# Token-tile loading, gate-stage order and epilogue engine split of a hybrid decoder layer

## The chip, the cores and the metric

One Trainium2 chip, all eight cores. Each core runs the same program on its own half of one of four sequences, and no core talks to another. The metric is the device time of the slowest core in microseconds (us), as a median over runs.

## The reference

One decoder layer on x of shape (4, 4096, 2048). An input projection feeds two head groups: gated linear attention (GLA) with four heads and a low-rank forget gate, and sliding-window attention (SWA) with 16 query heads, two key/value heads and a window of 128. Their outputs are concatenated and projected, then come a residual with layer norm and a squared-ReLU MLP with the same residual form.

```python
proj = jnp.einsum('bsd,de->bse', x, w_in[l])
q_g, k_g, v_g, g_g, gk_lo, q_s, k_s, v_s = jnp.split(proj, pts, axis=-1)
gk = jax.nn.log_sigmoid(gk_lo @ w_gk2[l] + b_gk[l]) / GATE_TAU   # forget gate, log
gla_out = gla_mixer(q_g, k_g, v_g, gk, g_g, gla_norm_w[l])
swa_out = swa_mixer(q_s, k_s, v_s, swa_sinks[l])
mix = jnp.concatenate([gla_out, swa_out], axis=-1) @ w_out[l]
x = layer_norm(ALPHA * x + mix, ln1_g[l], ln1_b[l])
hdn = jnp.square(jax.nn.relu(x @ w_up[l]))
x = layer_norm(ALPHA * x + hdn @ w_down[l], ln2_g[l], ln2_b[l])
```

## The kernel before

A core owns 2048 tokens and works in four passes of 1024 tokens (`do_pass`, from L358). Passes one and two run over the 2048 tokens ahead of its own (`x_prev`) and only build the recurrent state of GLA and the last key/value block of SWA (`full` is false). Passes three and four run over its own tokens (`x_own`) and do the whole layer. Every pass starts with a barrier over all engines (L100): each engine waits for the last operation of every other one, and for every DMA issued so far.

The head of a pass has two stages. **xT** (L362 to L375): eight tiles of 128 tokens are loaded by DMA from the POOL queue, which casts f32 to bf16 on the way, into two buffers `xtok` in region C. TensorE transposes each tile in 16 steps into two PSUM banks; ScalarE copies one bank (`g8 == 0`) and VectorE the other into `xT`. The load of tile t waits until the transposes of tile t-2 have read the buffer. **misc** (L390 to L432): with one weight block of 400 columns, the SWA keys and values (full passes; of the last 128 tokens alone in pass two) and the 16-column gate projection are made for both halves of 512 tokens; then, for four heads and two halves, a matmul, `Exp`, `Ln` on ScalarE and a running sum (`tensor_tensor_scan`, L427) on VectorE make the cumulative gate `c_f`. `negcC` (L430) needs all eight sums; the first GLA projection's operand `kdT` needs `negcC`.

Weights go through a ring of two buffers: `load_w` (L322) issues the next block on the POOL queue whenever one is taken, so POOL's order is the order of the calls. The misc block of a pass is already under way when the pass starts, and the call for it, after the eight tiles, issues the first GLA block. In pass one that call issues both.

After the GLA heads, SWA, output projection and MLP, a full pass ends in an epilogue (L716 to L746): for each of eight token tiles TensorE transposes the result back in four groups of 512 columns; each group is copied from PSUM into `z2` (two buffers) by VectorE (even groups) or ScalarE (odd), and `bn_stats` runs on VectorE after each copy. Then `bn_aggr` on VectorE, `Ln` and `Exp` on ScalarE, a small product (L739) on VectorE, the normalisation as one `Identity` over 2048 columns on ScalarE, a multiply by `g2bc` (L743) and an addition of `b2bc` (L744) on VectorE, and the store from SP's queue. POOL does no arithmetic anywhere in this kernel.

Of the kernel before, what the change touches and what calls it, by code (L numbers as in the profile page):

```python
# [169 lines left out]
def build_program():  # L170
# [17 lines left out]
    masks = din("masks", [128, 4 * 512])  # L188
    scanpat = din("scanpat", [128, NT])
# [10 lines left out]
    with es:  # L200
# [10 lines left out]
        masks_b = sb("masks_b", [128, 4, 512], BF16)  # L211
        pat_f = sb("pat_f", [128, NT], F32)
# [18 lines left out]
        stream_names = ["w0", "w1", "xtok0", "xtok1", "z0", "z1", "z2", "z3", "z4", "z5", "ost0", "ost1", "constp", "consts", "bc2"]  # L231
# [19 lines left out]
        xtok = [RC[:, 16384 + i * 2048: 16384 + (i + 1) * 2048] for i in range(2)]  # L251
# [11 lines left out]
        def record(P, wplan):  # L263
            T = P.t
            wlog = []
            bank_ctr = [0]
# [91 lines left out]
            def do_pass(xsrc, pi, full, first_own):  # L358
# [3 lines left out]
                for t in range(8):  # L362
                    sl = t % 2
                    dma("pool", f"xtok{sl}", xtok[sl].rearrange("p (a b) -> p a b", a=2),
                        xsrc[tok0 + t * 128: tok0 + (t + 1) * 128, :].rearrange("p (a b) -> p a b", a=2),
                        [], [T("xtok", sl)])
                    for g8 in range(2):
                        bk, bt = next_bank()
                        bkb = bk[:, :].bitcast(BF16)
                        for j in range(8):  # L370
                            dc = g8 * 8 + j
                            tr(bkb[:, j * 128:(j + 1) * 128], xtok[sl][:, dc * 128:(dc + 1) * 128], ident_b[:],
                               [T("xtok", sl)] + CONST, [bt])
# [18 lines left out]
                if full:  # L392
                    for g in range(2):
                        for half in range(2):
# [3 lines left out]
                    for tq in range(2):  # L398
                        bk, bt = next_bank()
                        for j in range(4):  # L400
                            t = tq * 4 + j
                            proj_tm(wv, wt, 256, 128, t, bk[:, j * 128:(j + 1) * 128], bt)
                        cp("dve", vs[:, 1 + tq * 4: 5 + tq * 4, :], bk[:, :].rearrange("p (t e) -> p t e", t=4), [bt], [T("vs", 1 + tq)])
                elif pi == 1:
                    for g in range(2):
                        bk, bt = next_bank()
                        for kc in range(16):
                            mm(bk[:, 0:128], wv[:, kc, g * 128:(g + 1) * 128], xT[:, kc, 896:1024], kc == 0, kc == 15,
                               [wt, T("xT", 0, 7), T("xT", 1, 7)], [bt])
                        cp("act", ksT[:, g, 1024:1152], bk[:, 0:128], [bt], [T("ksT", g, 1)])  # L410
                    bk, bt = next_bank()
                    proj_tm(wv, wt, 256, 128, 7, bk[:, 0:128], bt)
                    cp("dve", vs[:, 8, :], bk[:, 0:128], [bt], [T("vs", 2)])
                for half in range(2):
# [3 lines left out]
                for h in range(4):  # L418
                    for half in range(2):
# [6 lines left out]
                        P.add("dve", lambda hh, o=c_f[:, h, half * 512:(half + 1) * 512], d0=pat_f[:, half * 512:(half + 1) * 512], d1=tmpf[tf]:  # L426
                              hh.tensor_tensor_scan(o, d0, d1, 0.0, ALU.mult, ALU.add), [T("tmpf", tf)] + CONST, [T("c", h, half)])  # L427
                call = [T("c", h, half) for h in range(4) for half in range(2)]
# [115 lines left out]
                def swa_blocks(g):  # L544
# [3 lines left out]
                    def st1(b):  # L548
                        half = b // 4
                        pts = {}  # L550
                        for p in range(2):
                            for kb in range(2):
# [7 lines left out]
                                mm(bk[:, :], ident_b[:], masks_b[:, mi, :], False, True, CONST, [bt])  # L560
# [159 lines left out]
                for t in range(8):  # L720
# [23 lines left out]
                    tt("dve", ostage[os_], z2, b2bc, ALU.add, z2l + [T("g2bc")], [T("ost", os_)])  # L744
# [8 lines left out]
            return wlog  # L753

        plan = record(Prog(), None)
        P = Prog()
        record(P, plan)
# [5 lines left out]
def host_layout(x, w_in, w_gk2, b_gk, gla_norm_w, swa_sinks, w_out, ln1_g, ln1_b, w_up, w_down, ln2_g, ln2_b):  # L763
# [24 lines left out]
    scanpat = np.ones((128, NT), f)  # L788
# [17 lines left out]
    for c in range(8):  # L806
        b, half = c // 2, c % 2
        m = dict(common)
        m["x_own"] = np.ascontiguousarray(xs[b, half * NTOK:(half + 1) * NTOK])
        m["x_prev"] = np.ascontiguousarray(xs[b, 0:NTOK]) if half == 1 else np.zeros((NTOK, D), f)  # L810
        prev0 = prev if half == 1 else np.full((128, 128), NEG, f)
        m["masks"] = np.ascontiguousarray(np.concatenate(
            [np.tile(causal, (1, 4)), np.tile(cur, (1, 4)), np.tile(prev, (1, 4)), np.tile(prev0, (1, 4))], axis=1))
        in_maps.append(m)
# [16 lines left out]
```

How the kernel before makes its waits and increments, by code:

```python
        def run(h, e):  # L148
            for op in self.ops[e]:
                for d in op.waits:
                    sem = sems_stream[d.stream] if d.stream is not None else sems_eng[d.eng]
                    h.wait_ge(sem, d.sval)
                if op.fn is None:
                    if op.signal:
                        h.nop().then_inc(sems_eng[e], 1)
                    continue
                ins = op.fn(h)
                if op.stream is not None:
                    ins.then_inc(sems_stream[op.stream], 16)
                elif op.signal:
                    ins.then_inc(sems_eng[e], 1)
```

## Time and profile before

| | us |
|---|---|
| median of three runs | 3852.5 |
| lowest and highest | 3848.55, 4181.36 |
| the profiled execution | 3860.75 |
| its span on the slowest core (core 6) | 3859.4 |
| spans of the eight cores | 3794.3 to 3859.4 |
| TensorE busy | 3099.2 |
| VectorE busy | 1202.7 |
| ScalarE busy | 781.8 |
| POOL busy | 166.3 |

The span runs from the first to the last instruction of a core. Busy times of the engines overlap, so they don't add up to it. The highest of the three runs belongs to a disturbed execution.

### The profile page before, as it was taken

The page shows a single profiled execution, that of the slowest core. Times are in us where ns is not written, and L with a number is a line of the kernel's source. Part 1 is how long each engine was busy: PE and PEld are TensorE (multiplying, and loading weights), DVE is VectorE, ACT ScalarE, POOL GpSimd, SP SyncE. Part 2 cuts the span into 40 slices and gives each one's busy share as a digit, 9 for nine tenths or more (in the row PEclk, how much of TensorE's full clock was granted, in tenths as well). Part 3 has the DMA queues.
Part 4 walks back from the last instruction along what each step waited for, and adds up shares of the span by engine and source line. Part 5 has one row for each costly group of instructions (what it writes and reads, how often), then busy time and mean ns, then how long its engine had stood idle before and what let it go on. Part 6 is the DMA issues. An engine that isn't in the chain of part 4 may idle for free.

```text
span 3859.4 us, 42830 instructions; the slowest of 8 cores (3794.3 to 3859.4 us)
## 1 busy us (share of the span) xinstructions
PE 3099.2 (80%) x16034; PEld 1611.0 (42%) x16272; DVE 1202.7 (31%) x1713; ACT 781.8 (20%) x1600; POOL 166.3 (4%) x183
## 2 busy tenths in 40 slices
PE   3858587876769999999992587876779999999991
PEld 1536365423334444444441365423334444444441
DVE  1222222272212222232246222272212222323246
ACT  1332233330341000000002233331340000000002
POOL 0000000000000000000000000000000000000000
PEclk9969699988889999999995799978889999999995
DMA  6343533409524445534452533409434444554342
GB/s 100 58 77 51 77 50 50 66 1 163 99 44 66 72 71 79 85 57 73 75 87 87 88 50 50 66 2 185 75 51 62 73 77 77 83 82 59 62 77 87
DMA packets 242858, 279.08 MB, mean 72 GB/s; under 512 B 4048, under 2 KB 233696, under 8 KB 238048
## 3 DMA queue, kind: packets, MB, share of 16 engines
q0 software_dynamic: 236608, 237.83, 40.9%
q1 hardware_dynamic: 6048, 38.51, 2.7%
q8 instruction: 133, 2.18, 0.2%
q14 instruction: 69, 0.57, 0.1%
HBM read 497.36 MB, written 16.78 MB: 133 GB/s over the span
## 4 chain that ended last, share of the span: by engine, by line
PE 68%; DMA 13%; DVE 8%; ACT 6%; issue 5%; DVEq 0%; ACTq 0%; POOL 0%; POOLq 0%; SPq 0%
PE ps L281 66%; DMA wring<-w_up 5%; DMA wring<-w_out 3%; ACT regA L294 3%; PE ps L284 2%; ACT regC L294 2%; DVE regA L584 2%; DVE regA L297 1%; DMA regC<-x_own 1%; DMA regC<-x_prev 1%; DVE regC L297 1%; DVE regA L427 1%; DVE bnst L730 1%; DMA regC<-ln2row 1%; DVE regC L309 1%
## 5 line engine op out<-in xcount | busy, mean ns | idle before, releaser
L281 PE MATMUL ps<-regC,wring 128*128 128x512 bf16 (+2 forms) x5542 | 1249.3, 384 | 18.3 <-DMA wring<-w_in 9.9
L281 PE MATMUL ps<-regB,wring 128*128 128x512 bf16 x4014 | 901.3, 385 | 73.6 <-DMA wring<-w_up 43.7
L281 PEld LDWEIGHTS ps<-regC,wring 128*128 128x128 bf16 (+1 forms) x5664 | 559.0, 99 | 683.9 <-issue 49.6
L281 PEld LDWEIGHTS ps<-regB,wring 128*128 128x128 bf16 x4096 | 404.6, 99 | 570.1 <-issue 102.0
L297 DVE TENSOR_TENSOR regA<-regA,ps 128x512 f32<-128x512 f32 x512 | 352.0, 688 | 521.5 <-PE ps L281 521.5
L297 DVE TENSOR_TENSOR regC<-regC 128x512 bf16<-128x512 f32 (+1 forms) x288 | 250.5, 870 | 837.4 <-ACT regC L294 824.5
L294 ACT ACTIVATE regC<-ps 128x512 f32<-128x512 f32 x256 | 152.8, 597 | 1463.7 <-PE ps L281 1463.7
L281 PE MATMUL ps<-wring,regC 128*128 128x256 bf16 (+1 forms) x3344 | 359.8, 268 | 0.0
L281 PEld LDWEIGHTS ps<-wring,regC 128*128 128x128 bf16 x3344 | 315.5, 98 | 35.4
L281 PE MATMUL ps<-wring,regB 128*128 128x512 bf16 x1000 | 234.4, 395 | 68.6 <-DMA wring<-w_out 48.3
L284 PE MATMUL ps<-ident_b,regC 128*128 128x128 bf16 x640 | 68.1, 291 | 178.3 <-DMA regC<-x_own 91.5
L281 PEld LDWEIGHTS ps<-wring,regB 128*128 128x128 bf16 x1024 | 103.1, 101 | 200.1 <-issue 91.2
L284 PEld LDWEIGHTS ps<-ident_b,regC 128*128 128x128 bf16 x640 | 59.9, 134 | 187.6 <-issue 185.7
L284 PE MATMUL ps<-ident_f,regC 128*128 128x128 f32 x256 | 57.7, 420 | 96.3 <-ACT regC L294 96.3
L294 ACT ACTIVATE small<-small 128x1 f32<-128x1 f32 x192 | 40.0, 208 | 458.5 <-DVE small L648 310.5
L294 ACT ACTIVATE regA<-ps 128x512 bf16<-128x512 f32 (+1 forms) x160 | 95.5, 597 | 166.9 <-PE ps L281 163.6
L284 PE MATMUL ps<-ident_f,regA 128*128 128x128 f32 x256 | 49.2, 365 | 96.3 <-DVE regC L309 94.0
L307 ACT COPY regC<-ps 128x1024 bf16<-128x1024 bf16 (+1 forms) x64 | 49.4, 794 | 358.5 <-PE ps L284 358.5
L281 PE MATMUL ps<-regA 128*128 128x256 bf16 (+1 forms) x256 | 62.5, 265 | 63.5 <-DVE regA L297 61.2
L312 POOL DMA_DIRECT2D wring<-w_down x64 | 56.0, 874 | 1273.1 <-PE ps L281 1273.1
L303 DVE SCALAR_TENSOR_TENSOR regC<-regC,ps 128x512 f32<-128x512 f32 x64 | 44.0, 687 | 208.9 <-PE ps L281 178.3
L584 DVE RECIPROCAL regA<-regA 128x512 f32<-128x512 f32 x32 | 107.3, 3352 | 3.7 <-DVE regA L297 0.5
(75 smaller groups left out, 1410.9 us busy)
## 6 DMA issues: line engine op xcount, KB each, us to landing
wring<-w_up POOLq DMA_DIRECT2D x32, 2048.0 KB, 15.4
wring<-w_down POOLq DMA_DIRECT2D x64, 1024.0 KB, 8.5
wring<-w_in POOLq DMA_DIRECT2D x24, 1536.0 KB, 12.5
wring<-w_out POOLq DMA_DIRECT2D x16, 2048.0 KB, 17.6
regC<-x_own SPq DMA_DIRECT2D x16, 1024.0 KB, 12.4
y<-regC SPq DMA_DIRECT2D x16, 1024.0 KB, 3.9
regC<-x_prev POOLq DMA_DIRECT2D x16, 512.0 KB, 6.8
regC<-x_own POOLq DMA_DIRECT2D x16, 512.0 KB, 6.3
```

Of the source, the lines that this page charges most:

```text
L281: P.add("pe", lambda h: h.matmul(out, lhsT=lhsT, rhs=rhs, start=start, stop=stop), reads, writes)
L284: P.add("pe", lambda h: h.transpose(out, in_, ident), reads, writes)
L294: P.add("act", lambda h: h.activation(out, in_, func, **kw), reads, writes)
L297: P.add(eng, lambda h: h.tensor_tensor(out, in0, in1, op), reads, writes)
L303: P.add("dve", lambda h: h.scalar_tensor_tensor(out, in0, scalar, in1, op0, op1), reads, writes)
L307: P.add("act", lambda h: h.copy(out, in_), reads, writes)
L309: P.add(eng, lambda h: h.tensor_copy(out, in_), reads, writes)
L312: P.add(q, lambda h: h.dma_start(out=out, in_=in_), reads, writes, stream=stream)
L427: hh.tensor_tensor_scan(o, d0, d1, 0.0, ALU.mult, ALU.add), [T("tmpf", tf)] + CONST, [T("c", h, half)])
L584: P.add("dve", lambda hh, o=swtmp[sw]: hh.reciprocal(o, o), [T("swtmp", sw)], [T("swtmp", sw)])
L730: P.add("dve", lambda hh, o=bnst[:, zb, q, :], i=z2[:, q * 512:(q + 1) * 512]: hh.bn_stats(o, i), [T("z2", zb, q)], [T("bnst", zb)])
```

## The change

The xT stage gets four tile buffers instead of two. Two of them (`xtokp`) are memory of their own, so the first two tiles of the next pass are loaded while the present one runs; the other two stay in region C, which other stages use, so they are filled only after the barrier. A tile's call issues loads up to three tiles ahead of it. The misc stage is cut by halves of 512 tokens: four tiles are transposed, misc of half 0 is done, the other four are transposed, misc of half 1 is done. The scan pattern and the four masks shrink to what is not repeated (512 columns and 128 columns each); the mask matmul of SWA reads its mask with a step of zero over four heads. In the epilogue all four copies from PSUM go to ScalarE and the addition of `b2bc` goes to POOL.

```diff
-    masks = din("masks", [128, 4 * 512])
-    scanpat = din("scanpat", [128, NT])
+    masks = din("masks", [128, 4 * 128])
+    scanpat = din("scanpat", [128, 512])
+        xtokp = sb("xtokp", [128, 2, 2048], BF16)
-        xtok = [RC[:, 16384 + i * 2048: 16384 + (i + 1) * 2048] for i in range(2)]
+        xtok = [xtokp[:, 0, :], xtokp[:, 1, :], RC[:, 16384:18432], RC[:, 18432:20480]]
-                for t in range(8):
-                    sl = t % 2
-                    dma("pool", f"xtok{sl}", ...)
+                def x_tile(t):
+                    j = len(xlog)
+                    xlog.append(xsrc[tok0 + t * 128: tok0 + (t + 1) * 128, :])
+                    if xplan is None:
+                        want = j + 1
+                    else:
+                        want = min(len(xplan), j + 4)
+                    while xissued[0] < want:
+                        jj = xissued[0]
+                        if jj // 8 != j // 8 and jj % 8 >= 2:
+                            break
+                        src_rows = xlog[jj] if xplan is None else xplan[jj]
+                        dma("pool", f"xtok{jj % 4}", ...)
+                        xissued[0] += 1
+                    sl = j % 4
                     for g8 in range(2):
...
+                for t in range(4):
+                    x_tile(t)
                 wv, wt = load_w(w_in_v[:, :, 0:400], 16, 400)
+                def misc_half(half):
...
+                    for h in range(4):
                         mm(bk[:, :], wgk2_b[:, h * 128:(h + 1) * 128], gkloT[:, half * 512:(half + 1) * 512], ...)
                         tf = (h * 2 + half) % 4
                         act(tmpf[tf], bk[:, :], AF.Exp, ...)
                         act(tmpf[tf], tmpf[tf], AF.Ln, ...)
...
+                misc_half(0)
+                for t in range(4, 8):
+                    x_tile(t)
+                misc_half(1)
...
-                                mm(bk[:, :], ident_b[:], masks_b[:, mi, :], False, True, CONST, [bt])
+                                mm(bk[:, :], ident_b[:], masks_b[:, mi, :].unsqueeze(1).to_broadcast([128, 4, 128]), False, True, CONST, [bt])
...
-                        cp("act" if q % 2 else "dve", z2[:, q * 512:(q + 1) * 512], bk[:, :], [bt], [T("z2", zb, q)])
+                        cp("act", z2[:, q * 512:(q + 1) * 512], bk[:, :], [bt], [T("z2", zb, q)])
...
-                    tt("dve", ostage[os_], z2, b2bc, ALU.add, z2l + [T("g2bc")], [T("ost", os_)])
+                    tt("pool", ostage[os_], z2, b2bc, ALU.add, z2l + [T("g2bc")], [T("ost", os_)])
```

## Rows read from the trace of the kernel before

**Rows 1.** The page: the span, and TensorE's busy time.

```profile
span 3859.4 us, 42830 instructions; the slowest of 8 cores (3794.3 to 3859.4 us)
PE 3099.2 (80%) x16034; PEld 1611.0 (42%) x16272; DVE 1202.7 (31%) x1713; ACT 781.8 (20%) x1600; POOL 166.3 (4%) x183
```

**Rows 2.** Windows, four heads: length, busy PE, PEld, DVE, ACT, POOL, clock, DMA, GB/s.

```profile
28.40:90.60 62.20, 26.27 (x168) 17.11 (x170) 6.05 (x9) 11.03 (x13) 7.71 (x11) 1.00 0.81 119
214.60:268.10 53.50, 28.30 (x216) 20.84 (x218) 6.33 (x10) 11.56 (x15) 6.58 (x10) 0.60 0.67 109
392.00:463.90 71.90, 46.28 (x358) 30.53 (x362) 7.48 (x11) 13.37 (x18) 6.57 (x10) 0.70 0.52 81
2130.40:2197.60 67.20, 46.47 (x358) 30.53 (x362) 7.40 (x11) 13.37 (x17) 6.53 (x10) 0.71 0.54 87
```

**Rows 3.** Timeline (start, length, [idle]), pass three's head; DMA rate, 40 slices, 390 to 432.

```profile
392.02 1.09 POOL L312 DMA_DIRECT2D regC<-x_own  x2 [37.70 <-SPq L155]
398.48 1.86 PE L284 MATMUL ps<-ident_b,regC 128*128 128x128 bf16 x16 [15.75 <-DMA regC<-x_own]
400.96 1.86 PE L284 MATMUL ps<-ident_b,regC 128*128 128x128 bf16 x16 [0.62 <-DMA regC<-x_own]
402.93 0.69 DVE L309 COPY regC<-ps 128x1024 bf16<-128x1024 bf16 x1 [1.79 <-PE ps L284]
431.83 15.28 PE L281 MATMUL ps<-regC,wring 128*128 128x512 bf16 x62 [0.22 <-issue]
GB/s 0 0 0 0 70 156 215 203 203 152 0 0 59 66 195 191 207 226 70 0 0 59 144 215 164 160 203 55 0 43 62 215 199 109 156 148 121 135 108 124
```

**Rows 4.** Timeline of pass one: first weight loads, first projection.

```profile
59.96 2.33 POOL L312 DMA_DIRECT2D wring<-w_in  x2
78.64 9.37 PE L281 MATMUL ps<-regC,wring 128*16 128x512 bf16 x32 [9.86 <-DMA wring<-w_in]
```

**Rows 5.** DMA issues (KB, us to landing); then the first x load.

```profile
masks_b<-masks POOLq DMA_DIRECT2D x1, 512.0 KB, 7.9
negb<-b_gk SPq DMA_DIRECT2D x1, 2.0 KB, 5.6
...
28.42 1.08 POOL L312 DMA_DIRECT2D regC<-x_prev  x2 [14.47 <-ACT sinkexp L294]
```

**Rows 6.** Timeline around the end of pass three's misc stage.

```profile
461.84 0.67 ACT L294 ACTIVATE regA<-ps,negb 128x512 f32<-128x512 f32 x1
463.33 10.30 DVE L427 TENSOR_TENSOR_SCAN regA<-pat_f,regA 128x512 f32<-128x512 f32 x8 [8.21 <-ACT regA L294]
463.90 3.40 PE L281 MATMUL ps<-regC,wring 128*128 128x512 bf16 x15 [0.16 <-issue]
477.60 0.58 PE L284 MATMUL ps<-ident_b,regA 128*128 128x128 bf16 x4 [10.30 <-DVE regA L297]
```

**Rows 7.** Timeline, last epilogue: one token tile, start of the next.

```profile
3786.63 2.29 DVE L297 TENSOR_TENSOR regC<-regC 128x2048 f32<-128x2048 f32 x1 [2.29 <-ACT regC L294]
3789.09 2.29 DVE L297 TENSOR_TENSOR regC<-regC 128x2048 f32<-128x2048 f32 x1 [0.17 <-DVE regC L297]
3791.30 0.68 DVE L309 COPY regC<-ps 128x512 f32<-128x512 f32 x1
3792.09 1.49 DVE L730 BATCH_NORM_STATS2 bnst<-regC 128x6 f32<-128x512 f32 x2
3794.27 1.49 DVE L730 BATCH_NORM_STATS2 bnst<-regC 128x6 f32<-128x512 f32 x2
3796.82 0.16 DVE L303 SCALAR_TENSOR_TENSOR small<-small 128x1 f32<-128x1 f32 x1 [0.69 <-ACT small L294]
3799.08 1.05 ACT L307 COPY regC<-ps 128x512 f32<-128x512 f32 x2
3799.27 2.29 DVE L297 TENSOR_TENSOR regC<-regC 128x2048 f32<-128x2048 f32 x1 [2.29 <-ACT regC L294]
```

**Rows 8.** The page, costliest groups (busy, mean ns): VectorE's reciprocal.

```profile
L584 DVE RECIPROCAL regA<-regA 128x512 f32<-128x512 f32 x32 | 107.3, 3352 | 3.7 <-DVE regA L297 0.5
```

More of the change, by code:

```diff
@@ L261, in build_program, with record @@
         acc = f32v(RA, 0, 16384).rearrange("p (k t) -> p k t", k=16)
-        def record(P, wplan):
+        def record(P, wplan, xplan):
             T = P.t
             wlog = []
+            xlog = []
+            xissued = [0]
             bank_ctr = [0]
@@ L369, in do_pass @@
                         bkb = bk[:, :].bitcast(BF16)
-                        for j in range(8):
-                            dc = g8 * 8 + j
-                            tr(bkb[:, j * 128:(j + 1) * 128], xtok[sl][:, dc * 128:(dc + 1) * 128], ident_b[:],
+                        for jx in range(8):
+                            dc = g8 * 8 + jx
+                            tr(bkb[:, jx * 128:(jx + 1) * 128], xtok[sl][:, dc * 128:(dc + 1) * 128], ident_b[:],
                                [T("xtok", sl)] + CONST, [bt])
@@ L391, in do_pass @@
                 wv, wt = load_w(w_in_v[:, :, 0:400], 16, 400)
-                if full:
-                    for g in range(2):
-                        for half in range(2):
+                def misc_half(half):
+                    if full:
+                        for g in range(2):
                             bk, bt = next_bank()
@@ L397, in do_pass @@
                             cp("act", ksT[:, g, 128 + half * 512: 128 + (half + 1) * 512], bk[:, :], [bt], [T("ksT", g, half)])
-                    for tq in range(2):
                         bk, bt = next_bank()
                         for j in range(4):
-                            t = tq * 4 + j
+                            t = half * 4 + j
                             proj_tm(wv, wt, 256, 128, t, bk[:, j * 128:(j + 1) * 128], bt)
-                        cp("dve", vs[:, 1 + tq * 4: 5 + tq * 4, :], bk[:, :].rearrange("p (t e) -> p t e", t=4), [bt], [T("vs", 1 + tq)])
-                elif pi == 1:
-                    for g in range(2):
-                        bk, bt = next_bank()
[L407 to L414, printed above, removed]
+                        cp("dve", vs[:, 1 + half * 4: 5 + half * 4, :], bk[:, :].rearrange("p (t e) -> p t e", t=4), [bt], [T("vs", 1 + half)])
+                    elif pi == 1 and half == 1:
+                        for g in range(2):
+                            bk, bt = next_bank()
+                            for kc in range(16):
+                                mm(bk[:, 0:128], wv[:, kc, g * 128:(g + 1) * 128], xT[:, kc, 896:1024], kc == 0, kc == 15,
+                                   [wt, T("xT", 0, 7), T("xT", 1, 7)], [bt])
+                            cp("act", ksT[:, g, 1024:1152], bk[:, 0:128], [bt], [T("ksT", g, 1)])
+                        bk, bt = next_bank()
+                        proj_tm(wv, wt, 256, 128, 7, bk[:, 0:128], bt)
+                        cp("dve", vs[:, 8, :], bk[:, 0:128], [bt], [T("vs", 2)])
                     bk, bt = next_bank()
@@ L417, in do_pass @@
                     cp("act", gkloT[:, half * 512:(half + 1) * 512], bk[0:16, :], [bt], [T("gklo", half)])
-                for h in range(4):
-                    for half in range(2):
+                    for h in range(4):
                         bk, bt = next_bank()
@@ L425, in do_pass @@
                         act(tmpf[tf], tmpf[tf], AF.Ln, [T("tmpf", tf)], [T("tmpf", tf)], bias=1.0)
-                        P.add("dve", lambda hh, o=c_f[:, h, half * 512:(half + 1) * 512], d0=pat_f[:, half * 512:(half + 1) * 512], d1=tmpf[tf]:
+                        P.add("dve", lambda hh, o=c_f[:, h, half * 512:(half + 1) * 512], d0=pat_f[:, :], d1=tmpf[tf]:
                               hh.tensor_tensor_scan(o, d0, d1, 0.0, ALU.mult, ALU.add), [T("tmpf", tf)] + CONST, [T("c", h, half)])
+                misc_half(0)
+                P.label = f"{int(full)}{pi}:xT"
+                for t in range(4, 8):
+                    x_tile(t)
+                P.label = f"{int(full)}{pi}:misc"
+                misc_half(1)
                 call = [T("c", h, half) for h in range(4) for half in range(2)]
@@ L811, in host_layout @@
         prev0 = prev if half == 1 else np.full((128, 128), NEG, f)
-        m["masks"] = np.ascontiguousarray(np.concatenate(
-            [np.tile(causal, (1, 4)), np.tile(cur, (1, 4)), np.tile(prev, (1, 4)), np.tile(prev0, (1, 4))], axis=1))
+        m["masks"] = np.ascontiguousarray(np.concatenate([causal, cur, prev, prev0], axis=1))
         in_maps.append(m)
```

19 lines of the change are left out of this document (9 added, 10 removed).

## The prediction

> **What bounds the kernel now.** I read the page first, then windows and timelines of the stages that the diff touches. TensorE is busy 3099.2 of 3859.4 us [rows 1]; the change removes none of its matmuls, so all that can be won lies where TensorE waits: the four pass heads and the two epilogues.
>
> *The heads.* From the first x load to the first GLA projection they last 62.2, 53.5, 71.9 and 67.2 us, 254.8 in all, of which TensorE is busy 147 [rows 2]. In pass three the first load is issued at 392.02, the first transposes start at 398.48 and the second tile's at 400.96; misc starts only at 431.83 and the GLA projection at 463.90 [rows 3, 6]: 39.8 us of transposing eight tiles, where one takes TensorE 1.86, then 32.1 of misc. The DMA rate is a comb, six to eight slices of about a microsecond near 200 GB/s, then a gap down to 0 [rows 3]: with two buffers the next pair of loads waits for transposes. In pass one the two weight blocks are issued at 59.96, behind all x tiles, and the gate projection waits for its block until 78.64 [rows 4].
>
> *Behind each head.* The GLA projection's first matmuls end at 467.3, but TensorE then idles 10.30 us until 477.60: eight scans, 10.30 us in a chain with Exp and Ln that starts at 461.84, must end first [rows 6].
>
> *The epilogues.* A tile takes 12.64 us, from one multiply at 3786.63 to the next at 3799.27, and VectorE sets it: two passes over 2048 columns, two copies, four statistics, then a wait for ScalarE [rows 7].
>
> **The change, part by part.** *Constants.* Masks fall from 512 to 128 KB and the pattern by half. The load of `negb`, only 2 KB, took 5.6 us while the mask load of 7.9 was under way [rows 5], and it stands in the chain ahead of the first barrier, so the first x load at 28.42 moves up by something between 0 and those 5.6 plus the pattern's share; I take 4.
>
> *x tiles, passes two to four.* Take 0 at the barrier's release (392.02 in pass three). Tiles 0 and 1 lie in memory; tiles 2 and 3 are issued where 0 and 1 were, so they land as those did, and tile 3's transposes run from 8.9 to 10.8, its copy to 11.6 [rows 3]. Then misc of half 0 runs where formerly tiles were awaited. POOL's order now matters: tile 6 waits for tile 2's transposes (8.3), then comes the first GLA block, and only behind it tile 7, since `load_w` now stands between the halves. A tile of 512 KB at 210 GB/s takes 2.5 us; a block of 1.5 MB at 130, the rate at the end of that row, takes 12 [rows 3]. Data of tiles 2 to 6 flow from 2.9 to 15.4, the block to 27.4, tile 7 to 29.9; landing lags by 1.8, so tile 7 is there at 31.7. The loads for the next pass come after it and ahead of nothing that is awaited.
>
> *Full heads.* Half of misc is 16.0, so half 0 is done at 27.6, the Exp-Ln-scan chain of half 0 at about 33 (first Exp 1 us before that end, four steps at 10.30/8, and 0.4 because a half now turns over two `tmpf` buffers instead of four). Here is a new wait: ScalarE's copies of tiles 4 to 7 queue behind that chain and end at about 37. Half 1 takes 16.0 plus about 1.2 for a second start of the projections (62 matmuls in 15.28 against 15 in 3.40 [rows 3, 6]): with the copies' latency it ends at 55. Gain: 71.9 - 55 = 17 in pass three, 67.2 - 55 = 12 in pass four.
>
> *Pass two.* Its misc is 53.5 - 39.8 = 13.7; half 0 is only the gate projection, done at about 18, and half 1 waits for tile 7: 31.7, transposes and copies to 34.5, 10.5 of misc: 45. Gain 8.5.
>
> *Pass one.* Weight blocks now go out behind tile 6 instead of behind tile 7. Seven tiles flow to about 20.5, the misc block for 12 more and lands at 35; then the GLA block, then tile 7 at 47; half 1 ends at 57 against 62.2. Gain 5.
>
> *The chain.* Behind each head four scans are left instead of eight: half of 10.30, less 0.4, is 4.7 us off TensorE's idle time, four times: 19.
>
> Heads together: 4 + 17 + 12 + 8.5 + 5 + 19 = 65.
>
> *Epilogue, VectorE.* Gone from the period are 2.46 (3786.63 to 3789.09), 0.79 and 0.69 for the copies: 12.64 - 3.94 = 8.70. ScalarE's four copies at 1.05 for two start at 3799.08 and end inside the multiply that starts at 3799.27 [rows 7]: hidden. The first tile's multiply waits for the norm's rows as before, so seven periods count: 27.6 per epilogue.
>
> *Epilogue, POOL.* No row shows an addition on POOL. From below it costs what VectorE pays, 2.29; from above, at the pace of the slowest full-width operation, the reciprocal's 3352 ns for 512 columns, four times that, 13.4 [rows 7, 8]. I take 4.6, twice the lower, since that row is the same operation. It is hidden while it ends before ScalarE refills the buffer, which is 3799.08 - 3788.92 - 3.94 = 6.2 after the multiply's end. Only the last tile's addition lies bare: 4.6 - 2.46 = 2.1 more. So 25.5 per epilogue, 51 in both.
>
> The Trainium skill (GPSIMD Engine Reference, section 3.1) speaks against this edit: it gives 4497 ns for this very addition on GpSimd against 2293 on VectorE. The trace agrees on the second with 2.29; by the first figure the sum would be the same.
>
> *The mask matmul* keeps its size; at worst its 128 uses take one more matmul time of 0.23 each, 29 us; I take 0, as it streams as many columns.
>
> Sum: 65 + 51 = 116. The profiled execution took 3860.75, so 3745; the median of the runs lies 8 lower at 3852.5, and there it gives **3736**.
>
> **Rivals.** *A, the addition gets in VectorE's way.* The small product at L739 comes 4.0 us after the multiply (four statistics, 2.98, and 1.06). If VectorE can't run it while POOL adds, it starts after an addition of 4.6; the period becomes 4.6 + 0.1 + 2.45 + 2.29 = 9.44, an epilogue gains 20, the sum is 105 and the time 3747; with an addition of 7 it is 65 and 3787. For it: both engines work on the same buffers at once, which nothing in this kernel did; against it: no row.
>
> The Trainium skill (SBUF — State Buffer, "Who interferes with whom") has such a rule: a VectorE instruction with two SBUF inputs and a GpSimd instruction that reads SBUF shut each other out for a whole instruction. That product has two SBUF inputs; no row of before can bear it out.
>
> *B, the heads gain half.* If tile 7 comes later still behind the weight block, or copies behind the gate chain hold more than the 4 us I count, the heads give 30 to 40 instead of 65: 3761 to 3771, and 3776 with A. For it: blocks issued at 59.96 took until 78.64 [rows 4].
>
> *C, slower.* As A, but with an addition near the upper bound: each tile takes the addition plus 4.84. From 11.2 us on the two epilogues lose all that the heads gain; at 13.4 they lose 100 and the time is 3887. For slower by over 2% it would need 16.
>
> *D, the change does not do what it says*: tiles issued early are not there, or striding masks slow SWA by the 29 us: 3765 to 3800.
>
> **How the numbers follow.** About 2% (77 us) is what a measurement here tells from no change, that is 3775. My forecast has a chance of 0.55 (own range 3715 to 3755), A 0.23, B 0.13, C 0.04, D 0.05. Faster by over 2%: 0.55, 0.20 of A, 0.05 of B: 0.80. Within: 0.03 of A, 0.08 of B, 0.01 of C, 0.05 of D: 0.17. Slower: 0.03 of C. The range goes from 3705 (tile 7 not held up by the block, an addition of 2.3, copies well hidden) to 3785 (A with a slow addition, or B).
>
> **What would show it.** Right: heads of about 57, 45, 55 and 55 us; TensorE's idle time ahead of the `kdT` transposes near 5.6; tiles in the epilogue every 8.7 (A: 9.4), with the addition between 2.3 and 6.2. The head steps are wrong if TensorE does not wait for ScalarE's copies of tiles 4 to 7 in full passes, or in passes one and two for tile 7 behind the weight block. The whole is wrong if the SWA stage or the MLP changes its length, or if the epilogue's period goes over 12.64.

## The result and the profile after

The changed kernel takes 0.979 of the time of the kernel before (95% interval 0.9769 to 0.9812): at 3852 us that is 81 us won, where the prediction had 116. The prediction gave a chance of 0.80 to a gain of over 2%; 2.1% was measured, and the interval, 1.9 to 2.3%, lies on both sides of that mark. The profiled execution took 3769.09 us against 3860.75. Times here and below are those of undisturbed runs; the kernels called e2, e4 and, on one half of the chip, e5 were disturbed when they were profiled, and of them only the lengths of stages are used.

The page of the changed kernel, its span and TensorE's busy time, answers to [rows 1]:

```profile
span 3767.3 us, 43116 instructions; the slowest of 8 cores (3720.4 to 3767.3 us)
PE 3104.8 (82%) x16272; PEld 1600.4 (42%) x16272; DVE 1152.0 (31%) x1665; ACT 797.8 (21%) x1632; POOL 238.6 (6%) x199
```

TensorE's work is what it was, POOL has 72 us more and VectorE 51 less. The windows of the four heads answer to [rows 2] (length, then busy PE, PEld, DVE, ACT, POOL, granted clock, DMA share, GB/s):

```profile
24.03:86.79 62.76, 25.02 (x168) 14.38 (x169) 10.04 (x12) 14.37 (x19) 8.83 (x13) 0.95 0.94 135
209.75:257.28 47.53, 26.71 (x211) 18.25 (x210) 10.43 (x13) 15.01 (x21) 6.60 (x10) 0.67 0.82 122
379.81:438.95 59.14, 45.36 (x360) 27.50 (x357) 11.42 (x14) 16.73 (x23) 6.59 (x10) 0.79 0.65 98
2084.50:2139.13 54.63, 43.35 (x359) 26.51 (x357) 11.43 (x14) 16.73 (x23) 5.58 (x8) 0.85 0.49 87
```

Forecast were 57, 45, 55 and 55. Pass one gained nothing. The last epilogue, one token tile and the start of the next, answers to [rows 7] (start, length, what ran, and in brackets the idle time before it and what ended that):

```profile
3737.16 2.29 DVE L300 TENSOR_TENSOR regC<-regC 128x2048 f32<-128x2048 f32 x1 [2.29 <-ACT regC L297]
3739.37 3.08 DVE L752 BATCH_NORM_STATS2 bnst<-regC 128x6 f32<-128x512 f32 x4
3739.72 4.50 POOL L300 TENSOR_TENSOR regC<-regC 128x2048 f32<-128x2048 f32 x1 [4.87 <-DVE regC L300]
3742.55 0.26 DVE L755 BATCH_NORM_AGGREGATE small<-bnst 128x2 f32<-128x24 f32 x1
3743.51 0.72 DVE L306 SCALAR_TENSOR_TENSOR small<-small 128x1 f32<-128x1 f32 x1 [0.69 <-ACT small L297]
3746.52 2.29 DVE L300 TENSOR_TENSOR regC<-regC 128x2048 f32<-128x2048 f32 x1 [2.29 <-ACT regC L297]
```

The period is 9.36 us, where 12.64 was and 8.70 was forecast. The small product, 0.16 us before [rows 7], now takes 0.72, and its end at 3744.23 is that of POOL's addition, 3739.72 + 4.50 = 3744.22.

The slowest core is another one in every execution, so stages are compared below by their means over the eight cores of the profiled execution (us; a head runs from the first x load after the barrier to the first GLA projection, a chain from there to the `kdT` transposes, the long stages are SWA, output projection and MLP):

```
                    before    after     won   forecast
start to first load   28.2     24.4     3.8      4
head of pass one      59.7     63.0    -3.3      5
head of pass two      52.3     46.9     5.4      8.5
head of pass three    69.1     57.3    11.8     17
head of pass four     66.3     56.5     9.8     12
four chains           54.9     40.3    14.6     19
GLA, passes 1 and 2  223.2    225.9    -2.7      0
long stages, 3 and 4 3060.1   3052.4    7.7      0
two epilogues        218.2    176.4    41.8     51
span                3831.8   3742.8    89.0    116
```

The 7.7 of the long stages are not claimed for the change: from core to core one such stage varies between 1514 and 1552 us in the kernel before. Without them 81 are left.

What ended the waits in the heads is in the timelines. Pass one (its first x load is at 24.03):

```profile
40.65 2.33 POOL L315 DMA_DIRECT2D wring<-w_in  x2
43.49 0.56 POOL L315 DMA_DIRECT2D regC<-x_prev  x1 [0.51 <-PE ps L287]
62.11 5.87 PE L284 MATMUL ps<-regC,wring 128*16 128x512 bf16 x16 [19.17 <-issue]
74.75 3.74 ACT L310 COPY regC<-ps 128x1024 bf16<-128x1024 bf16 x4
75.09 1.05 PE L287 MATMUL ps<-ident_b,regC 128*128 128x128 bf16 x16 [2.50 <-ACT regA L297]
79.15 5.88 PE L284 MATMUL ps<-regC,wring 128*16 128x512 bf16 x16 [3.00 <-DVE regC L312]
```

The weight blocks go out at 40.65 instead of 59.96 [rows 4] and the gate projection runs at 62.11 instead of 78.64, 16.5 us earlier; but half 1 still waits until 79.15. Two things end just ahead of that. ScalarE copies the four tiles only from 74.75, behind the gate chain of half 0 (the `Exp`, `Ln` and scans of its four heads). And tile 7, issued at 43.49 behind both weight blocks, lands 31.4 us later at 74.85, and its transposes start at 75.09; on all eight cores they start 0.24 us after it has landed. The bracket of that row names ScalarE, whose `Ln` ends at 74.85 as well. e6 and e4 below take the two apart. Pass two (first load 209.75): tile 7, issued 2.3 us behind the GLA block, is transposed 21.6 us after its issue:

```profile
220.78 1.17 POOL L315 DMA_DIRECT2D wring<-w_in  x1 [0.47 <-DMA regC<-x_prev]
223.07 0.54 POOL L315 DMA_DIRECT2D regC<-x_prev  x1 [1.12 <-PE ps L287]
244.63 1.87 PE L287 MATMUL ps<-ident_b,regC 128*128 128x128 bf16 x16 [11.14 <-DMA regC<-x_prev]
```

Pass three (first load 379.81), which answers to [rows 3, 6]:

```profile
390.89 1.86 PE L287 MATMUL ps<-ident_b,regC 128*128 128x128 bf16 x16 [2.26 <-DMA regC<-x_own]
393.70 9.07 PE L284 MATMUL ps<-regC,wring 128*128 128x512 bf16 x32 [0.94 <-DVE regC L312]
416.62 3.74 ACT L310 COPY regC<-ps 128x1024 bf16<-128x1024 bf16 x4
420.97 9.09 PE L284 MATMUL ps<-regC,wring 128*128 128x512 bf16 x32 [4.22 <-DVE regC L312]
438.46 0.69 ACT L297 ACTIVATE regA<-ps,negb 128x512 f32<-128x512 f32 x1 [0.61 <-PE ps L284]
438.95 3.63 PE L284 MATMUL ps<-regC,wring 128*128 128x512 bf16 x16
449.46 0.58 PE L287 MATMUL ps<-ident_b,regA 128*128 128x128 bf16 x4 [6.89 <-DVE regA L300]
```

Tile 3 is transposed 11.1 us after the first load, half 1 waits 4.22 for the copies, and TensorE idles 6.89 us ahead of the `kdT` transposes where it idled 10.30.

### The profile page after: what moved, and what is told of

The parts are those of the page before. It is cut to its first block, busy times and chain, and to the rows that moved or that the text cites. A ratio compares the mean times of both kernels' runs of the same rounds, so it can differ in the third digit from the quotient of the medians.

```text
span 3767.3 us, 43116 instructions; the slowest of 8 cores (3720.4 to 3767.3 us)
## 1 busy us (share of the span) xinstructions
PE 3104.8 (82%) x16272; PEld 1600.4 (42%) x16272; DVE 1152.0 (31%) x1665; ACT 797.8 (21%) x1632; POOL 238.6 (6%) x199
## 4 chain that ended last, share of the span: by engine, by line
PE 70%; DMA 12%; DVE 7%; ACT 6%; issue 5%; POOL 0%; DVEq 0%; ACTq 0%; POOLq 0%; SPq 0%
PE ps L284 68%; DMA wring<-w_up 5%; DMA wring<-w_out 3%; ACT regA L297 3%; DVE regA L606 2%; DVE regA L300 2%; PE ps L287 1%; DMA regC<-x_prev 1%; DVE bnst L752 1%; ACT regC L297 1%; DMA regC<-ln2row 1%; DVE regA L442 1%; DMA wring<-w_in 1%; DMA regC<-x_own 0%; DVE S_f L306 0%
## 5 line engine op out<-in xcount | busy, mean ns | idle before, releaser
L284 PE MATMUL ps<-regC,wring 128*128 128x512 bf16 (+2 forms) x5664 | 1275.9, 387 | 34.4 <-issue 19.2
L300 DVE TENSOR_TENSOR regC<-regC 128x512 bf16<-128x512 f32 (+1 forms) x272 | 213.9, 787 | 839.1 <-ACT regC L297 828.3
L310 ACT COPY regC<-ps 128x512 f32<-128x512 f32 (+1 forms) x96 | 63.7, 731 | 284.6 <-PE ps L287 284.6
L297 ACT ACTIVATE small<-small 128x1 f32<-128x1 f32 x192 | 40.1, 209 | 381.0 <-DVE small L670 211.0
L297 ACT ACTIVATE regA<-ps,lnpa 128x128 f32<-128x128 f32 x256 | 91.3, 497 | 22.2 <-PE ps L287 22.2
L287 PEld LDWEIGHTS ps<-ident_f,regC 128*128 128x128 f32 x256 | 51.9, 224 | 102.2 <-issue 102.2
## 6 DMA issues: line engine op xcount, KB each, us to landing
wring<-w_up POOLq DMA_DIRECT2D x32, 2048.0 KB, 17.9
regC<-x_own SPq DMA_DIRECT2D x16, 1024.0 KB, 11.6
```

What stands on the lines that cost most here:

```text
L284: P.add("pe", lambda h: h.matmul(out, lhsT=lhsT, rhs=rhs, start=start, stop=stop), reads, writes)
L287: P.add("pe", lambda h: h.transpose(out, in_, ident), reads, writes)
L297: P.add("act", lambda h: h.activation(out, in_, func, **kw), reads, writes)
L300: P.add(eng, lambda h: h.tensor_tensor(out, in0, in1, op), reads, writes)
L310: P.add("act", lambda h: h.copy(out, in_), reads, writes)
```

## The experiments

**Theories.** T1: the epilogues lost 9 us of the forecast because VectorE's small product is shut out while POOL adds. T1': POOL's addition is itself too slow and its buffer comes free late. T2: the heads fell short by three queues: tile 7 behind the weight block, copies behind the gate chain, the weight block behind x tiles. T2': the four buffers themselves brought less, and the order of work has no part in it. The times of e3, e6 to e9 and e11 are of one run each; what an edit is worth is read from the lengths of stages, as means over the cores.

**e1, the changed kernel with the epilogue of before.**

```diff
-cp("act", z2[:, q * 512:(q + 1) * 512], ...)
+cp("act" if q % 2 else "dve", z2[:, q * 512:(q + 1) * 512], ...)
-tt("pool", ostage[os_], z2, b2bc, ALU.add, ...)
+tt("dve", ostage[os_], z2, b2bc, ALU.add, ...)
```

> Changed kernel with the epilogue of before (copies alternate between ScalarE and VectorE, the addition on VectorE): the pass heads alone. If heads and epilogue are worth what the two traces show and do not touch each other, the tile period in the epilogue is 12.64 us again, the four heads last about 63, 47.5, 59 and 55 us as in the changed kernel, and the time falls by 45 to 50 us against before (ratio 0.987 to 0.988). If the heads are worth the 65 of the prediction and something else in the changed kernel takes it back: ratio 0.983.

Measured: 3810.16 us in the middle of three runs, a ratio of 0.9876 (0.978 to 0.9971). The 48 us that this stands for can't be told, at this interval, from the 39 that the table gives to the start, heads, chains and GLA stages, nor from the 65 of the prediction. The lengths tell more: the epilogues have their 108.8 and 109.0 us again and the heads are those of the changed kernel within 0.8 us.

**e2, the kernel before with the new epilogue** (the same four lines the other way round).

> Kernel of before with the new epilogue alone (all four copies on ScalarE, the addition on POOL). Theory that POOL's addition blocks the small product at L739: period 9.4 us per tile, the product 0.7 us instead of 0.16, 21 us less in each epilogue, 42 in all, ratio 0.989. The forecast of 51 without blocking: period 8.7, ratio 0.987. Heads unchanged at 62, 53.5, 72 and 67 us.

Measured: epilogues of 88.5 and 88.1 us, 20.4 and 21.2 less than before; heads within 1.4 us of those before. By these lengths the two halves of the change don't touch each other.

**e3, POOL's addition left out** (the output lacks `b2bc`).

```diff
-tt("dve", z2, z2, g2bc, ALU.mult, ...)
-tt("pool", ostage[os_], z2, b2bc, ALU.add, ...)
+tt("dve", ostage[os_], z2, g2bc, ALU.mult, ...)
```

> Changed kernel without the addition of b2bc: VectorE's multiply by g2bc writes the store's buffer, POOL does nothing in the epilogue; the output lacks the bias of the last norm. If the small product waits for POOL's read of the same memory, its duration goes from 0.73 back to 0.16 us and the tile period from 9.37 to about 8.7 (seven periods, 4.7 us, and the last addition of 4.5 less per epilogue: some 9 us each). If the longer period comes from the four copies on ScalarE, it stays at 9.4 and only the last addition goes.

Measured (timeline of the last epilogue, VectorE alone):

```profile
3701.04 2.29 DVE L300 TENSOR_TENSOR regC<-regC 128x2048 f32<-128x2048 f32 x1 [2.36 <-ACT regC L297]
3707.38 0.16 DVE L306 SCALAR_TENSOR_TENSOR small<-small 128x1 f32<-128x1 f32 x1 [0.69 <-ACT small L297]
3709.91 2.29 DVE L300 TENSOR_TENSOR regC<-regC 128x2048 f32<-128x2048 f32 x1 [2.36 <-ACT regC L297]
```

The product takes 0.16 again and the period is 8.87. An epilogue takes 80.4 instead of 88.2: 7 x 0.5 from the periods and 4.5 from the last tile's bare addition make 8.0, for 7.8 measured. The addition costs something beside its own engine.

**e5, the product with one tensor operand.** POOL adds as in the changed kernel; the product of mean and reciprocal deviation takes the second as a scalar for each partition.

```diff
-stt(nm, mv[:, 0:1], -1.0, rs, ALU.mult, ALU.mult, ...)
+ts("dve", nm, mv[:, 0:1], rs, -1.0, ALU.mult, ALU.mult, ...)
```

> Changed kernel; the small product at L761 (-mean times rs) is made by tensor_scalar, with the mean as its only streamed input and rs as a per-partition scalar, instead of scalar_tensor_tensor with two streamed inputs in SBUF. If two streamed inputs are what waits for POOL's addition, the product falls from 0.73 to about 0.2 us and the tile period from 9.37 to 8.8, some 4 us less per epilogue (88 becomes 84). If any VectorE instruction that reads this memory waits, nothing changes.

Measured (timeline of the last epilogue):

```profile
3713.86 2.29 DVE L300 TENSOR_TENSOR regC<-regC 128x2048 f32<-128x2048 f32 x1 [5.09 <-DMA regC<-ln2row]
3716.42 4.49 POOL L300 TENSOR_TENSOR regC<-regC 128x2048 f32<-128x2048 f32 x1 [46.36 <-DVE regC L300]
3720.20 0.21 DVE L303 TENSOR_SCALAR small<-small 128x1 f32<-128x1 f32 x1 [0.70 <-ACT small L297]
3722.71 2.29 DVE L300 TENSOR_TENSOR regC<-regC 128x2048 f32<-128x2048 f32 x1 [2.29 <-ACT regC L297]
```

The product starts at 3720.20 and is done in 0.21 while POOL is still adding (until 3720.91). The period is 8.85 and an epilogue 84.8. This settles T1 against T1': the addition takes as long as before, the buffer comes free as before, only the form of one 128x1 instruction differs, and the 0.5 us of each period are back.

**e4, tile 7 of pass two issued ahead of the GLA block.**

```diff
+if xplan is not None:
+    x_fetch(len(xlog), len(xlog) + 4)      # issues tiles up to three ahead
 wv, wt = load_w(w_in_v[:, :, 0:400], 16, 400)
```

> Changed kernel with one order on POOL's queue swapped: the load of tile 7 is issued ahead of the first GLA weight block instead of behind it. If tile 7 queues behind that block, TensorE's wait of 11 us for it in pass two goes and that head falls from 47.5 to about 38 us; pass one gets its misc block one tile later, 63 becomes 65; the heads of passes three and four stay at 59 and 55, since there the copies behind the gate chain end last. If the tile is late for another reason (bandwidth), pass two stays at 47.

Measured: the head of pass two 39.2 us instead of 46.9; pass one 65.6 instead of 63.0, where a tile more stands ahead of the block that is awaited. So 7.7 us of pass two hang on that one place in POOL's queue. In pass one tile 7 now lands 29.1 us after the first load instead of 51.7, and half 1 starts only at 57.9, behind ScalarE's copies: they alone are enough to hold it.

**e7, e4 and pass one's weight block issued ahead of its x tiles.**

```diff
-        if i == 0:
-            issue_w(0, wplan[0])           # in load_w
...
+if wplan is not None and not wlog:
+    issue_w(0, wplan[0])                   # behind the first barrier
```

> Tile 7 ahead of the first GLA block, and in pass one the misc block ahead of all x tiles. If pass one waits for the misc block, which lands 38 us after the first load, its head falls from 63 to about 50 us; the tiles come 12 us later, which that saves many times over. If it waits for bandwidth as such, since the same bytes have to come, the head stays above 58. Pass two as in the run with tile 7 first: 39.

Measured: heads of 55.7 and 39.0. Windows of passes one and two (columns as above):

```profile
25.14:82.44 57.30, 26.23 (x169) 14.62 (x169) 10.04 (x12) 14.38 (x19) 7.63 (x12) 0.94 1.01 148
205.59:245.55 39.96, 27.43 (x212) 18.33 (x210) 10.33 (x13) 14.91 (x21) 6.60 (x10) 0.70 0.99 145
```

Pass one misses the expected 50 by 6: the first x tile now waits behind the block, 19 us (issued at 25.14, transposed at 44.44; the block went out at 23.95). The DMA engines are full in both windows; whichever load is put first, the other is late.

**e6, the tiles' copies ahead of the gate chain.** The chain becomes a function of its own, called after the next half's transposes.

```diff
 misc_half(0)
 for t in range(4, 8):
     x_tile(t)
+gate_chain(0)
 misc_half(1)
+gate_chain(1)
```

> Changed kernel with tiles 4 to 7 transposed and copied ahead of the Exp-Ln-scan chain of half 0, not behind it. If ScalarE's copies behind that chain are what holds half 1 in full passes, TensorE's wait of 4.2 us before half 1 goes and the heads of passes three and four fall by 4 to 5 us, pass one's by about 5; pass two, which waits for tile 7's load, stays at 47. If the copies are not the limit, all heads stay within 1 us.

Measured: 50.7 and 48.2 us for the heads of passes three and four, 6.6 and 8.3 less, where 4 to 5 were expected. Timeline of pass three, whose first load is at 381.36:

```profile
411.76 2.84 ACT L310 COPY regC<-ps 128x1024 bf16<-128x1024 bf16 x3
416.67 7.07 PE L284 MATMUL ps<-regC,wring 128*128 128x512 bf16 x32
```

Half 1 starts 35.3 us after the first load (41.2 in the changed kernel) and without a wait; and its first 32 matmuls take 7.07 us instead of 9.09. That is the part that I had not expected.

The other half of the expectation failed: pass one's head, forecast 5 us shorter, is 63.7 for 63.0 before, and pass two's 47.7 for 46.9. Timeline of pass one, whose first load is at 23.82:

```profile
76.01 1.87 PE L287 MATMUL ps<-ident_b,regC 128*128 128x128 bf16 x16 [6.55 <-DMA regC<-x_prev]
79.62 6.36 PE L284 MATMUL ps<-regC,wring 128*16 128x512 bf16 x16
```

With the copies out of the way TensorE waits 6.55 us for tile 7's load, and half 1 starts 55.9 us after the first load (55.4 in the changed kernel). So tile 7 alone is also enough to hold pass one; e4 and e6 each remove one of two waits that end together.

**e8, four buffers and no interleaving**: all eight tiles, then misc, as in the kernel before.

```diff
-for t in range(4):
+for t in range(8):
     x_tile(t)
...
-for t in range(4, 8):
-    x_tile(t)
 misc_half(1)
```

> Changed kernel with all eight tiles transposed ahead of misc, four buffers and the loads across passes kept: prefetch without interleaving. If the interleaving is what fills TensorE's wait for tiles, the heads of passes three and four grow towards 62 us. By a count from the traces it is not: six tiles stream in about 20 us, the last is copied at 23, and misc of 32 follows: 55 in passes three and four (57 in the changed kernel), 37 to 39 in pass two (47), about 56 in pass one (63), and the chain behind each head stays near 10.

Measured: heads of 61.0, 39.5, 57.5 and 53.0, 211.0 together where the changed kernel has 223.7; 3749.09 us. Pass one was expected at 56 and misses it by 5. The interleaving as it is ordered costs 12 us, 7.4 of them in pass two, where tile 7 no longer stands behind the GLA block; the gain of the heads is that of the buffers. T2' is right in this much, that this order brings nothing. e6's order alone only draws level with e8 (210.3 together); an order that is worth having is e9's below, with 190.4.

**e9, e4, e6 and e5 together.**

> The changed kernel with three of the single edits together: tile 7 of pass two is issued ahead of the GLA weight block, the transposes of the second half stand ahead of the gate chain of the first, and the small product takes its scalar as a per-partition scalar. If the three gains are independent they add: the head of pass two some 47 to 39 us, the heads of passes three and four 57 to 50 and 48, pass one 63 to 65, the epilogues 88 to 85 each, about 27 us in all, 3740 to 3745. If they stand for the same wait (the second half of a head ends on its tiles, whichever edit is made), pass two keeps its 39 and nothing of the copies' gain adds there, and the sum is that of passes three and four and the epilogues alone.

Measured: 3732.09 us; heads of 58.0, 35.4, 49.1 and 47.9, epilogues of 84.9 and 84.5. The gains more than add. In pass two the copies' gain comes on top of the tile's (35.4 against 39). In pass one, where e4 lost 2.6 and e6 0.7, both together win 4.9.

**e11, e9 with the gate projection first in each half**, and the chain of half 1 ahead of the last projections (in pass one, which has none, behind it).

```diff
 def misc_half(half):
+    bk, bt = next_bank()
+    proj_fm(wv, wt, 384, 16, half, bk, bt)
+    cp("act", gkloT[:, half * 512:(half + 1) * 512], bk[0:16, :], ...)
     if full:
         for g in range(2):
+            if g == 1 and half == 1:
+                gate_chain(1)
...
```

> The combined version, and the gate projection stands first in each half, with the gate chain of the second half ahead of the last projections. It tests what the kdT transposes wait for: if it is the chain of Exp, scans and Exp that starts only when the gate projection has run at the end of the head, then the chain runs under the projections left and the stretch from the first GLA projection to the kdT transposes falls from 10 to 3 to 6 us in the passes two, three and four, pass one staying at 9.7. If the transposes wait for something else that ends then (the GLA matmuls themselves take about 3.4 us for each of 15 groups, or the weight block), the stretch stays at 9 to 10. Time by the first: 12 to 18 us less than the combined version.

Measured: 3707.77 us; heads and chains together 215.9 us instead of 230.5, 14.6 less; the rest of the 24 us between the two runs lies in stages that the edit doesn't touch. The chain is 9.7 us in pass one, as expected, 7.7 in pass two, where 3 to 6 were expected, and 5.3 in the full passes. The timeline of pass three, GLA projection and `kdT` transposes:

```profile
411.97 3.40 PE L284 MATMUL ps<-regC,wring 128*128 128x512 bf16 x15
417.09 0.38 PE L287 MATMUL ps<-ident_b,regA 128*128 128x128 bf16 x4 [1.72 <-DVE regA L300]
```

From one to the other it takes 5.1 us, and TensorE idles 1.72 of it, where it was 10.5 and 6.89 (the 3.40 us are 15 matmuls together). The wait was the chain's.

**e10, e11 with pass one's loads at the very start**: the identity on a DMA stream of its own, x tiles 0 to 3 and the weight block first of all, no barrier ahead of pass one.

> The version with the chain first, and in addition the start of pass one moved into the start of the program: the identity matrix has a stream of its own, x tiles 0 to 3 and the block of small weights are issued first of all, and no barrier stands between the constants and pass one. What it tells: whether pass one's head (63 us after 24 us of constants, 87 in all) is bound by when its weight block is issued and what is queued ahead of it. By that account the first GLA projection comes at 50 to 60 us of the span rather than at 87, and the whole is 3660 to 3705, ratio to the kernel before 0.95 to 0.962. If the loads are bound by the rate of the DMA queues at the start (constants, four tiles and two blocks share them), the first projection still comes at 75 or later, and the whole is 3715 to 3730.

Measured: 3692.28 and 3692.53 us. The first GLA projection comes at 66 us of the span instead of 82: between the two cases. The timeline shows why:

```profile
20.55 1.87 PE L287 MATMUL ps<-ident_b,regC 128*128 128x128 bf16 x16 [1.20 <-DMA regC<-x_prev]
34.84 0.51 POOL L315 DMA_DIRECT2D wgk_b<-w_gk  x1 [28.74 <-DMA masks_b<-masks]
38.17 0.58 DVE L303 TENSOR_SCALAR negb<-negb 128x4 f32<-128x4 f32 x1 [38.17 <-DMA wgk_b<-w_gk]
45.17 2.48 DVE L312 COPY regC<-ps 128x1024 bf16<-128x1024 bf16 x4
```

Four tiles are transposed by 22.4, but POOL waits until 34.84 for the masks, VectorE's first constant waits for what POOL then issues, and the tiles' copies stand behind it until 45.17.

**e12, e10 with a DMA stream for each small constant**, the gate weights ahead of the block, the masks after it, the clears waiting for nothing.

> The version before it, whose trace shows pass one's copies out of PSUM behind VectorE's first constants until 45.17 (they wait for the gate weights, 38.17, which POOL issued only when the masks had landed, 34.84), though the first four tiles were transposed by 22.4. Here each small constant has a stream of its own, the gate weights are issued ahead of the weight block and the masks after it, and the clears wait for nothing. If that queue was the bound, the copies start at 15 to 20, the gate projection when the weight block lands (25 to 32 instead of 51), and the first GLA projection at 48 to 55 instead of 66: 3674 to 3682. If the loads are the bound (the next four tiles and the GLA block must come at 150 to 168 GB/s after the first 3.5 MB), the projection still gains only to 60 to 64, and the whole lies at 3686 to 3690.

Measured: a ratio of 0.9562 (0.9534 to 0.9589), by four runs of 3673.31 to 3684.61 us. This is the best version, 2.3% below the changed kernel by the two ratios. The copies start at 18.05. Timeline and windows of the start:

```profile
33.52 5.44 PE L284 MATMUL ps<-regC,wring 128*16 128x512 bf16 x16 [9.64 <-issue]
57.84 5.23 PE L284 MATMUL ps<-regC,wring 128*128 128x512 bf16 x16 [0.43 <-DMA wring<-w_in]
```

```profile
10.00:20.00 10.00, 4.57 (x41) 4.13 (x42) 1.39 (x3) 1.78 (x3) 1.06 (x2) 1.00 1.02 166
40.00:50.00 10.00, 5.83 (x53) 3.74 (x51) 2.76 (x4) 4.50 (x6) 1.07 (x2) 0.70 1.10 152
```

The gate projection comes at 33.5 instead of 51, the GLA projection at 58 instead of 66, and the wait ahead of it, 0.43 us, is for its weights: from 10 us on the DMA engines are busy throughout, at 152 to 175 GB/s. The result lies between the two cases: the queue was worth 8 us, and the busy DMA engines fit the rest, which no run tests alone.

## Why the prediction was right or wrong

**Right.** TensorE's work did not change and the gain lies in heads, chains and epilogues. The constants gave 3.8 us for 4 (first x load at 24.03 instead of 28.42 [rows 5]). The mask matmul with the step of zero costs nothing: 389 ns in the median before and after. VectorE's reciprocal, 3352 ns [rows 8], is 3353. The addition on POOL takes 4504 ns in the mean of 16, for 4.6. The Trainium skill (GPSIMD Engine Reference, section 3.1) has 4497, and the trace agrees. The wait of half 1 for ScalarE's copies behind the gate chain is there in full passes, and nearly as long as was said: from the end of half 0's gate projection to the start of half 1 11.1 us, forecast 10.2. So is the wait for tile 7 behind the weight block in passes one and two (e6, e4).

The outcome is near rival B together with A, which the prediction put at 3776 (the ratio gives 3772): the start, heads and chains gave 42 us of the 65, the epilogues 42 of the 51.

**Wrong: the epilogue's period.** The step "hidden while it ends before ScalarE refills the buffer" asked only whether the buffer is free, and took VectorE as free to work beside POOL. Rival A happened, with its numbers: period 9.36 for 9.44, 20.9 us an epilogue for 20; against the forecast 9.2 us are missing in both epilogues. e3 and e5 show it from both sides, and with e5's form the forecast's own numbers nearly hold: 24.3 us an epilogue for 25.5, a period of 8.85 for 8.70. e5 changes the operation as well as its inputs, so that the number of inputs is what counts is not shown by a run. I had given A 0.23 for want of a row. The Trainium skill (SBUF — State Buffer, "Who interferes with whom") states both sides of it: a VectorE instruction with two SBUF inputs and a GpSimd instruction that reads SBUF exclude each other for a whole instruction, one with at most one SBUF input, outside the two-port modes, does not contend. The rows agree, 0.72 against 0.21 us, even for one element in each partition. Here the rule deserved more than the trace's silence gave it.

**Wrong: the heads, 23.7 us for 42.5.** There are two parts. First, the forecast took the heads of the slowest core as those of the kernel: 62.2, 53.5, 71.9 and 67.2 [rows 2], where the means over the cores are 59.7, 52.3, 69.1 and 66.3. That is 7.4 us which the cores of the kernel before did not have to give in the mean. (Between the slowest cores of the two profiles the heads fall by 30.7, from 254.8 to 224.1, but these are two different cores.) Second, the heads after came later than worked out, by 6.0, 1.9, 2.3 and 1.5 us in the mean:
- Pass one (6.0). The step that failed is "then tile 7 at 47". The sum, 35 for the misc block and 12 for the GLA block, is where the GLA block ends; the 2.5 of tile 7 itself, which the sum for pass two has, were left out. Measured were 37.0, 48.9 and 51.7 us after the first load, and half 1 started at 55.4, where 47 + 2.8 were forecast. The copies behind the gate chain, counted in full heads and left out here, end at the same time: e6, without them, starts half 1 at 55.9, and e4, without tile 7's wait but with the gate projection of half 0 3.0 later, at 57.9. While tile 7 stands behind the GLA block the earlier weight block is worth nothing: e8, where the gate projection comes 8 us later (70.58), still ends its head 2 us earlier.
- Pass two (1.9). The wait for tile 7 behind the block was named; the tile was transposed 33.9 us after the first load in the mean (34.9 on the slowest core) for 31.7. e4 shows what the order itself costs, 7.7.
- Full heads (2.3 and 1.5). That tiles 2 and 3 "land as those did" is nearly right in the mean: tile 3 is transposed 9.5 and 8.6 us after the first load for 8.9, and the 11.1 of the slowest core in pass three is the latest of eight (7.6 to 11.1). Half 0 starts at 12.4 and 11.5 for 11.6. From there to the start of half 1 it takes 27.0 in both passes for 26.2; the wait for the copies, 0.9 longer than forecast, is in it. And the second start of the projections was put at 1.2 us; 32 matmuls take 9.09 after the wait and 7.07 without it (e6), 2.0, and half 1 lasts 17.9 and 18.0 for 17.2.

**Wrong: the chains, 14.6 for 19, a term counted twice.** From the first `Exp` to the transposes it was 15.76 us [rows 6] and is 11.00 (438.46 to 449.46): the 4.76 that were forecast. But I took the gain from the head's end, and the first `Exp` now comes 0.49 ahead of that end instead of 2.06: 1.57 us of this gain were already in the head's length.

**Not foreseen: the GLA stages of passes one and two**, 1.2 and 1.5 us longer in the mean, and about as much in e1, e3 and e6 to e9; e10 and e11 have 0.6 and 0.8 in pass two, e12 next to nothing. Of it 0.5 and 0.1 are where the stage is taken to end: the next pass's first load is issued 1.38 and 1.04 us after the stage's last operation for 0.92. The rest goes with matmuls at the lower clock. In pass two of the slowest cores three groups of 16 matmuls follow a wait of some 2.2 us, at 319.16, 346.52 and, in the kernel before, 358.88; each takes 5.30 us at a granted clock of 0.68, while the other such group of the kernel before, at 333.20, takes 3.62 at 1.00. Why it hits one group more after the change stays open.

Of the 116 us forecast, heads miss 18.8, epilogues 9.2, chains 4.2, the GLA stages 2.7: 35 of the 116, which leaves the 81 that the timing shows. Apart from the GLA stages, put at nothing, the sign of every part but pass one's was right.

## What to carry to other kernels

When work is split in halves to overlap loads, look at the in-order queues of every engine that serves both halves, and expect that two of them hold the same stage, so that moving one alone wins nothing (e4 and e6 in pass one): here ScalarE's copies stood behind a gate chain, a tile behind a weight block and VectorE's copies behind a constant, and reordering, with the buffers already there, DMA streams split and the form of one instruction changed, brought the time from 0.979 to 0.956 of the kernel before. Before moving elementwise work to POOL, list VectorE's instructions that run beside it and how many SBUF tensors each reads; the smallest of them can set the period. A stage's length should be taken from all cores, and a gain in one stage should be measured from the event that starts it, not from a border that moves as well.

## What the runs showed of the hardware

- One element in each partition is enough to be shut out: 0.72 us for a product that takes 0.16, ending with POOL's addition within 0.01 us, and 0.21 in a form with a scalar for each partition, beside the running addition.
- TensorE ran at half its clock behind waits in the heads. Windows of the changed kernel at the start of half 0 and of half 1 of pass three, and of e6 where the projections of half 1 follow without a wait:

```profile
393.70:397.70 4.00, 4.00 (x10) 1.43 (x11) 0.00 (x0) 0.00 (x0) 0.54 (x1) 0.50 1.03 180
420.97:424.97 4.00, 4.00 (x10) 1.43 (x11) 0.00 (x0) 0.00 (x0) 0.00 (x0) 0.50 0.02 4
424.97:430.00 5.03, 5.03 (x25) 2.24 (x24) 0.00 (x0) 0.59 (x1) 0.00 (x0) 0.99 0.00 0
```

```profile
416.67:420.67 4.00, 4.00 (x19) 1.86 (x20) 2.56 (x3) 3.60 (x7) 0.00 (x0) 1.00 0.81 162
```

  The granted clock of half 1 is 0.50 (1.2 GHz) in the first four microseconds, behind a wait of 4.22, and 0.99 (2.4 GHz) behind them; without the wait it is 1.00 from the start, 19 matmuls in the time of 10. Half 0 starts at 0.50 too, behind single tiles' transposes with waits between them, the last of 0.94. In half 1 the wait cost its length and 2.0 us more, which is part of why e6 won more than expected; the rest is that half 1 starts 4.8 and 6.3 us earlier in the mean, where 4 to 5 were expected.
- A load issued behind a larger one on POOL's queue can land long after its own size would say: 512 KB issued 2.3 us behind 1.5 MB were transposed 21.6 us after their issue, when TensorE had idled 11.14 for them, where the first tiles of a pass are transposed 6.5 us after theirs [rows 3].
